# A two-layer transformer forward on one core: the first MLP product turned so that its weights are stationary, and a new order of the first units

## The chip, the cores and the metric

One Trainium2 chip, one of its cores. The metric is the device time of one execution in microseconds (us). The kernel before takes 1918.77 us, the median of 3 runs (1918.5 to 1918.95).

## What is computed

The input `x` is 256 rows of 2048 numbers in float32. It passes through a first block (stick-breaking attention and an MLP with squared ReLU) and then through two layers of a second block (latent attention beside a gated convolution). Only the MLP of the first block and the first product of all are changed:

```python
def rms_norm(x, g):
    xf = x.astype(jnp.float32)
    y = xf * lax.rsqrt(jnp.mean(xf * xf, axis=-1, keepdims=True) + EPS)
    return (y * g.astype(jnp.float32)).astype(x.dtype)

def squared_relu_mlp(h, w_in, w_out):
    return jnp.square(jax.nn.relu(h @ w_in)) @ w_out

hn = rms_norm(h, norm_mix_g[i])
mix = stick_breaking_attention(hn, sb_w_qkv[j], sb_q_norm_g[j], sb_k_norm_g[j], sb_w_o[j])
h = h + mix
h = h + squared_relu_mlp(rms_norm(h, norm_mlp_g[i]), mlp_w_in[i], mlp_w_out[i])
```

`w_in` of the MLP is 2048 x 8192, `w_out` 8192 x 2048. The division of a row by its root mean square (the row's deviation, `rstd`) is a factor per row, so it can be taken out of `h @ w_in`, and, since it is positive and the activation squares it, out of `w_out` as its square.

## The kernel before

**Products in three parts.** TensorE's inputs are rounded (type fp32r). Each operand is therefore split: a high half, rounded, and a low half, the difference. A product is the sum of three matmuls: high by high, low weights by high `x`, high weights by low `x` (L759, L760, L761 in `rows`). `AH` and `AL` hold the two halves of the transposed input of the products `qkv` and `m1` (16 tiles of 128 model dimensions by 256 rows), `BH` and `BL` those of `wo` and the second MLP product.

**Units.** All weights are streamed once. The list `units` holds 648 pieces of up to 128 x 1024 numbers, most of them 256 rows of a matrix by 512 columns, 512 KB. SyncE loads them in the order of the list `items` into five buffers `RAW`. Beside the weights the list holds 192 pieces of `ada_w`, which VectorE alone uses up (`ADA`, L1174). ScalarE rounds a unit to `WH` (L1146), VectorE makes `WL = RAW - WH` (L1177), TensorE then runs 12 matmuls on it. `WH` and `WL` have four buffers (`NH`). `split[step]` says at which step of ScalarE's and VectorE's programs a unit's halves are made: for unit `u` mostly step `u - 4`. A `RAW` buffer is loaded again when its `WL` is made.

**The order.** All engines walk the same list `after[step]`: the side tasks that follow unit `step`, written out by hand. On ScalarE and VectorE a step's tasks stand ahead of the halves of that step, and each engine works its instructions in order. `x_turn(g, i)` transposes two tiles of `x` on TensorE, ScalarE and VectorE then write the high and low halves into `AH` and `AL`. For the first product it is listed at step `i - 2`. `x_square` sums the squares of `x` on ScalarE. `keep_warm` are matmuls on zeros at the start.

**PSUM.** Four banks are two pairs; a chunk of 512 columns of a product accumulates in one pair (bank `t` for the row half `t`), the next chunk in the other. The other four banks `T` are for transposes and small products.

**The MLP.** `m1_units(e)` lists the first product for 1024 hidden columns: two chunks of 512, each of 8 units of 256 rows. `x` is stationary (128 x 128) and 512 columns of weights move; the result has rows of `x` on the partitions. ScalarE evicts it as `RN = relu(rstd * P)` (L926, L927), `hid_turn` transposes it on TensorE (four transposes of 128 x 128 for each half of a chunk, helper `turn` at L496), ScalarE squares it (L935) and rounds it (L939) to `BH`, VectorE makes `BL` (L1177). `m2_units(e)` multiplies these 1024 hidden columns by their rows of `w_out`, 4 chunks of 4 units, and `x_add` (L1201) adds each chunk to `X`; for the last chunk of all `x_end_` does it (L1216). The order is m1(0), then m1(e), m2(e - 1) for e = 1 to 7, then m2(7).

**The start.** The first unit is loaded and split in two halves (`w_first`, `x_first`, L826, L831). TensorE runs four `keep_warm`, the transposes of the first two tiles of `x`, three more `keep_warm`, `x_turn("qkv", 1)`, two more, and then unit 0.

Of the kernel before, what the change touches and what calls it, by code (L numbers as in the profile page):

```python
# [7 lines left out]
F32R = mybir.dt.float32r  # L8
# [4 lines left out]
K = 1024  # L13
# [67 lines left out]
def build(nc, A, out):  # L81
    ctx = ExitStack()
    with ctx:
# [15 lines left out]
        AH = put("AH", [128, 16, 256], F32R)  # L99
        AL = put("AL", [128, 16, 256], F32R)  # L100
# [54 lines left out]
        RN = put("RN", [128, 2, 2, 512], off=oS + 16 * K)  # L155
# [70 lines left out]
        for j in range(4):  # L226
            for kind in range(3):
# [3 lines left out]
                if kind < 2:  # L231
                    after[d].append(("qk_evict", j, kind))
                    after[d + 1].append(("qk_norm", j, kind))
                    after[d + 5].append(("qk_turn", j, kind))
# [19 lines left out]
        def m1_units(e):  # L254
            for c in (2 * e, 2 * e + 1):
# [4 lines left out]
                after[d + 1].append(("hid_turn", c, 0))  # L260
                after[d + 2].append(("hid_turn", c, 1))
# [133 lines left out]
        for u in range(NU):  # L395
            step = held.get(u, u - 2 if u < 3 else max(u - 4, 0))
# [51 lines left out]
        hid_sq, hid_high, hid_low = tally("hid_square"), tally("hid_high"), tally("hid_low")  # L448
# [11 lines left out]
                   lnexp, tn_mask, a_exp, a_mask, bh_high, hid_sq, hid_high, hid_low, pads, tabs, sig, lat_sq, lat_ms, lat_r, lat_high,  # L460
# [26 lines left out]
        def tensor_program(e):  # L487
# [204 lines left out]
            def p_turn(l, c, i):  # L692
# [6 lines left out]
                         hid_turn=hid_turn, h_turn=h_turn, glu=glu, lat_turn=lat_turn, att_turn=att_turn, att_scores=att_scores,  # L699
# [3 lines left out]
            def await_rows(g, k):  # L703
                if (g, k) == ("qkv", 0):
                    pass
                elif g in ("qkv", "m1"):
                    e.wait_ge(*T.emptied(("x_turn", g, k // 2)))
                elif g == "wo":
                    e.wait_ge(*T.emptied(("av", k // 4, k // 2 % 2)))
                elif g[0] == "m2":  # L710
                    e.wait_ge(*hid_low.at(2 * g[1] + k // 4, k // 2 % 2))
# [23 lines left out]
            keep_warm(3)  # L735
            x_turn("qkv", 1)
            keep_warm(2)
            def enter(n):
# [5 lines left out]
                if n:  # L744
                    e.wait_ge(w_low, n + 1)

            def rows(n, k, t):
                u, s = units[n], n % NH
                H, L = low_of[u.g]
# [3 lines left out]
                if n == 0 and t == 0:  # L753
                    e.wait_ge(*T.emptied(("x_first", k)))
                    e.wait_ge(*((w_low, 1) if k else first_l.at(0)))
                wh, wl = WH[:, s, k * u.w:(k + 1) * u.w], WL[:, s, k * u.w:(k + 1) * u.w]
                o = P[:, 2 * u.pair + t, 0:u.w]
                xh, xl = H[:, u.k0 + k, t * 128:(t + 1) * 128], L[:, u.k0 + k, t * 128:(t + 1) * 128]
                e.matmul(o, xh, wh, start=u.first and k == 0, stop=False)  # L759
                e.matmul(o, xh, wl, start=False, stop=False)  # L760
                return e.matmul(o, xl, wh, start=False, stop=u.last and k == u.nk - 1)  # L761

            def side_tasks(n):
                for name, *a in after[n]:
# [1034 lines left out]
```

## Time and profile before

| what | value |
|---|---|
| median of 3 runs | 1918.77 us |
| the profiled execution | 1918.41 us |
| span of it, first to last instruction | 1916.6 us |
| TensorE busy | 1908.9 us (100%), 9030 matmuls |
| loads of stationary tiles (PEld) | 1598.7 us (83%) |
| VectorE busy | 1516.9 us (79%) |
| ScalarE busy | 1045.7 us (55%) |
| DMA read | 441.39 MB, 231 GB/s over the span |
| granted TensorE clock | 1.000 |

In the profile PE is a matmul on TensorE, PEld the load of its stationary tile, DVE VectorE, ACT ScalarE, POOL GpSimd, SP SyncE. Matmuls are pipelined: the duration in a record holds the latency too and overlaps with the next one, so the distance between two starts is another number than the duration. L12 is line 12 of the kernel; a helper's line stands for all who call it.

### The profile page before, as it was taken

The page shows a single profiled execution, that of the slowest core. Times are in us where ns is not written, and L with a number is a line of the kernel's source. Part 1 is how long each engine was busy: PE and PEld are TensorE (multiplying, and loading weights), DVE is VectorE, ACT ScalarE, POOL GpSimd, SP SyncE. Part 2 cuts the span into 40 slices and gives each one's busy share as a digit, 9 for nine tenths or more (in the row PEclk, how much of TensorE's full clock was granted, in tenths as well). Part 3 has the DMA queues.
Part 4 walks back from the last instruction along what each step waited for, and adds up shares of the span by engine and source line. Part 5 has one row for each costly group of instructions (what it writes and reads, how often), then busy time and mean ns, then how long its engine had stood idle before and what let it go on. Part 6 is the DMA issues. An engine that isn't in the chain of part 4 may idle for free.

```text
span 1916.6 us, 24537 instructions
## 1 busy us (share of the span) xinstructions
PE 1908.9 (100%) x9030; PEld 1598.7 (83%) x9030; DVE 1516.9 (79%) x2066; ACT 1045.7 (55%) x1541; POOL 137.3 (7%) x88
## 2 busy tenths in 40 slices
PE   9999999999999999999999999999999999999999
PEld 7888888888888888888888888888888888888887
DVE  5798888777777777777686568888898688888986
ACT  6656556555544444444445455566655555667562
POOL 1232233000000000000000000001100000010000
PEclk9999999999999999999999999999999999999999
DMA  7787877889888898888887556655556466555554
GB/s 260 243 278 241 301 244 249 269 278 315 284 297 286 291 303 283 309 286 296 293 294 250 195 154 181 194 162 162 162 194 195 146 194 174 174 168 160 195 189 143
DMA packets 226410, 445.18 MB, mean 232 GB/s; under 512 B 15883, under 2 KB 57885, under 8 KB 226035
## 3 DMA queue, kind: packets, MB, share of 16 engines
q1 hardware_dynamic: 225875, 443.42, 71.1%
q8 instruction: 72, 1.18, 0.2%
q14 instruction: 47, 0.39, 0.1%
q10 hardware_dynamic: 416, 0.19, 0.0%
HBM read 441.39 MB, written 2.16 MB: 231 GB/s over the span
## 4 chain that ended last, share of the span: by engine, by line
PE 97%; DVE 1%; DMA 1%; ACT 0%; issue 0%; SPq 0%; POOL 0%; ACTq 0%; DVEq 0%
PE P L759 30%; PE P L761 30%; PE P L760 30%; PE P L496 2%; PE P L596 1%; PE P L635 1%; PE P L634 1%; DMA RAW<-in_sb_w_qkv_dram 1%; PE P L620 0%; PE P L556 0%; DVE WL L1177 0%; PE P L642 0%; PE P L535 0%; PE P L536 0%; ACT WH L1146 0%
## 5 line engine op out<-in xcount | busy, mean ns | idle before, releaser
L1177 DVE TENSOR_TENSOR WL<-RAW,WH 128x1024 fp32r<-128x1024 f32 (+1 forms) x649 | 790.4, 1224 | 286.2 <-ACT WH L1146 283.5
L1146 ACT ACTIVATE WH<-RAW 128x1024 fp32r<-128x1024 f32 (+1 forms) x647 | 669.0, 1045 | 523.9 <-PE P L761 336.6
L759 PE MATMUL P<-WH,AH 128*128 128x512 f32 (+1 forms) x1536 | 603.2, 393 | 1.0 <-DVE AL L1174 0.7
L761 PE MATMUL P<-WH,AL 128*128 128x512 f32 (+1 forms) x1536 | 593.8, 387 | 0.0
L760 PE MATMUL P<-WL,AH 128*128 128x512 f32 (+1 forms) x1536 | 592.9, 386 | 0.0
L759 PE MATMUL P<-WH,BH 128*128 128x512 f32 x896 | 352.5, 393 | 0.0
L761 PE MATMUL P<-WH,BL 128*128 128x512 f32 x896 | 349.1, 390 | 0.0
L760 PE MATMUL P<-WL,BH 128*128 128x512 f32 x896 | 348.8, 389 | 0.0
L761 PEld LDWEIGHTS P<-WH,AL 128*128 128x128 f32 x1536 | 288.3, 188 | 58.6
L759 PEld LDWEIGHTS P<-WH,AH 128*128 128x128 f32 x1536 | 288.6, 188 | 57.6 <-DVE AL L1174 1.0
L760 PEld LDWEIGHTS P<-WL,AH 128*128 128x128 f32 x1536 | 288.8, 188 | 54.6
L1174 DVE SCALAR_TENSOR_TENSOR ADA<-RAW,CC,ADA 128x1024 f32<-128x1024 f32 x180 | 237.9, 1322 | 0.1
L1174 DVE SCALAR_TENSOR_TENSOR CA<-UT,DW,CA 128x256 f32<-128x256 f32 x480 | 204.2, 477 | 0.0
L761 PEld LDWEIGHTS P<-WH,BL 128*128 128x128 f32 x896 | 168.2, 188 | 35.5
L759 PEld LDWEIGHTS P<-WH,BH 128*128 128x128 f32 x896 | 168.3, 188 | 34.1
L760 PEld LDWEIGHTS P<-WL,BH 128*128 128x128 f32 x896 | 168.4, 188 | 33.9
L1607 POOL TENSOR_TENSOR ST<-ST,CST 128x4 f32<-128x4 f32 (+3 forms) x36 | 67.1, 1864 | 1504.0 <-DVE ST L1174 911.8
L1201 DVE TENSOR_TENSOR X<-X,P 128x512 f32<-128x512 f32 x70 | 44.8, 682 | 5.4 <-PE P L761 5.3
L1177 DVE TENSOR_TENSOR BL<-FB,BH 128x512 fp32r<-128x512 f32 x32 | 22.1, 692 | 25.2 <-ACT BH L939 25.2
L807 ACT ACTIVATE JX<-X 128x512 f32<-128x512 f32 x32 | 20.2, 631 | 39.6 <-DVE X L1201 21.5
L935 ACT ACTIVATE FB<-P 128x512 f32<-128x512 f32 x32 | 19.1, 598 | 29.0 <-PE P L496 29.0
L1041 ACT ACTIVATE KV<-P,ST 128x128 f32<-128x128 f32 x32 | 9.1, 368 | 33.8 <-DVE ST L1434 33.8
(267 smaller groups left out, 1433.9 us busy)
## 6 DMA issues: line engine op xcount, KB each, us to landing
RAW<-in_ada_w_dram SPq DMA_DIRECT2D x192, 512.0 KB, 5.0
RAW<-in_mlp_w_in_dram SPq DMA_DIRECT2D x128, 512.0 KB, 4.7
RAW<-in_mlp_w_out_dram SPq DMA_DIRECT2D x128, 512.0 KB, 5.3
RAW<-in_sb_w_qkv_dram SPq DMA_DIRECT2D x95, 512.0 KB, 5.3
RAW<-in_w_in_dram SPq DMA_DIRECT2D x80, 512.0 KB, 4.0
RAW<-in_w_in_dram SPq DMA_DIRECT2D x128, 256.0 KB, 3.2
RAW<-in_w_out_dram SPq DMA_DIRECT2D x64, 512.0 KB, 4.5
RAW<-in_sb_w_o_dram SPq DMA_DIRECT2D x32, 512.0 KB, 5.4
```

The costliest lines, as they stand in the source:

```text
L496: m = e.transpose(pb[:, (2 * i + t) * 128:(2 * i + t + 1) * 128], src[:, t, kt * 128:(kt + 1) * 128], IDN)
L596: m = e.matmul(pb[:, k * 128:(k + 1) * 128], X[:, t, (4 * q + k) * 128:(4 * q + k + 1) * 128], DG[:, t, :], start=True, stop=True)
L634: e.matmul(pb[:, o:o + n], TT[:, 0, qs], TT[:, 1, ks], start=True, stop=False)
L759: e.matmul(o, xh, wh, start=u.first and k == 0, stop=False)
L760: e.matmul(o, xh, wl, start=False, stop=False)
L761: return e.matmul(o, xl, wh, start=False, stop=u.last and k == u.nk - 1)
L807: e.activation(scratch, x, ACT.Square, scale=scale, accum_out=total).then_inc(*tally.up(*name))
L1146: e.activation(WH[:, n % NH, 0:size], RAW[:, i % NR, 0:size], ACT.Copy).then_inc(w_high, 1)
L1174: return e.scalar_tensor_tensor(out=o, in0=x, scalar=s, in1=y, op0=op0, op1=op1)
L1177: return e.tensor_tensor(o, x, h.bitcast(F32), ALU.subtract)
L1201: m = e.tensor_tensor(o, o, psum(g, c, t), ALU.add)
L1607: return e.tensor_tensor(o, x, MH.to_broadcast([128, n]), ALU.pow)
```

## The change

- **The first MLP product (`m1`).** A unit is now 512 rows of `w_in` by 256 columns, four row tiles of 128 x 256, still 512 KB. A chunk is 256 hidden columns, of 4 units; there are 32 chunks. In `turned_unit` the weights are stationary, 128 x 128, and `x` moves: `WH` by the high and low halves of `x` side by side (512 columns, `AHL` is now one tile with both), `WL` by the high half (256 columns). A bank holds 128 hidden columns: 256 numbers of high `x` and low weights, 256 of low `x`. `hid_turn` and `RN` are gone, as the result has the hidden columns on the partitions.
- **Its eviction.** ScalarE copies the low parts to `HID`, VectorE adds them to the others, then `max(v, 0) * v` gives the squared ReLU; `hid_split` rounds to `BH` (ScalarE) and makes `BL` (VectorE), once per chunk of 256.
- **Its order.** The first two chunks go in turns, first half of the rows of both, then the second half. `await_rows` waits for two `x_turn` in place of one.
- **The row deviation.** It is left out of the eviction. `rms_square` squares it once, and `x_add` and `x_end_` of the second product multiply by it: `x + P * rstd^2`, one scalar_tensor_tensor in place of a tensor_tensor.
- **The first units.** One `keep_warm` in place of five stands between the first transposes and unit 0. Units 0 to 3 run by part: all products that need the high halves alone, then those with `WL`, then those with `AL`, each behind its own wait. `x_turn("qkv", 1)` and `x_turn("qkv", 2)` are inside units 0 and 1. The halves of units 3 to 9 are made one step later than before (those of unit 4 two steps), `x_square` of the input moves from steps 2 to 5 to steps 4 to 7, `rms` from 5 to 7, and the eviction of the first chunk one step back.

```diff
-                for k in range(0, 16, 2):
-                    unit("m1", c, A["mlp_w_in"][0], k * 128, k, 2, c * 512, 512, k == 0, k == 14)
+            for cs in (((0, 1),) if e == 0 else ()) + tuple((c,) for c in range(4 * e + (2 if e == 0 else 0), 4 * e + 4)):
+                for lo, hi in ((0, 8), (8, 16)):
+                    for c in cs:
+                        for k in range(lo, hi, 4):
+                            unit("m1", c, A["mlp_w_in"][0], k * 128, k, 4, c * 256, 256, k == 0, k == 12)
...
-            step = held.get(u, u - 2 if u < 3 else max(u - 4, 0))
+            step = held.get(u, u - 2 if u < 5 else (u - 3 if u < 9 else max(u - 4, 6)))
...
-            after[2 + c].append(("x_square", "in", c))
-        after[5] += [("rms_part", "in"), ("rms", "in")]
+            after[4 + c].insert(0, ("x_square", "in", c))
+        after[7] += [("rms_part", "in"), ("rms", "in")]
...
-            def hid_turn(c, i):
-                pb = bank(("hid", c, i))
-                e.wait_ge(*emptied("m1", c))
-                turn(pb, RN[:, c % 2, :, :], 0, 2 * i)
-                turn(pb, RN[:, c % 2, :, :], 1, 2 * i + 1).then_inc(*T.filled(("hid", c, i)))
...
-            keep_warm(3)
-            x_turn("qkv", 1)
-            keep_warm(2)
+            keep_warm(1)
...
+            def first_unit():
+                for k in range(2):
+                    e.wait_ge(*((w_high, 1) if k else first_h.at(0)))
+                    e.wait_ge(*x_high.at("first", k))
+                    for t in range(2):
+                        product(0, k, t, 0)
+                    e.wait_ge(*((w_low, 1) if k else first_l.at(0)))
+                    for t in range(2):
+                        product(0, k, t, 1)
+                    e.wait_ge(*T.emptied(("x_first", k)))
+                    for t in range(2):
+                        m = product(0, k, t, 2)
+                    if k == 0:
+                        x_turn("qkv", 1)
+                m.then_inc(unit_done, 1)
+
+            def unit_by_part(n):
+                e.wait_ge(*x_high.at("qkv", n))
+                e.wait_ge(w_high, n + 1)
+                parts = [(k, t) for k in range(2) for t in range(2)]
+                for k, t in parts:
+                    product(n, k, t, 0)
+                if n == 1:
+                    x_turn("qkv", 2)
+                e.wait_ge(w_low, n + 1)
+                for k, t in parts:
+                    product(n, k, t, 1)
+                e.wait_ge(*T.emptied(("x_turn", "qkv", n)))
+                for k, t in parts:
+                    m = product(n, k, t, 2)
+                m.then_inc(unit_done, 1)
+                side_tasks(n)
...
+            def turned_unit(n):
+                u, s = units[n], n % NH
+                for k in range(u.nk):
+                    for i in range(2):
+                        w, o, kt = slice(k * 256 + i * 128, k * 256 + (i + 1) * 128), P[:, 2 * u.pair + i, :], u.k0 + k
+                        last = u.last and k == u.nk - 1
+                        both = lambda: e.matmul(o.rearrange("p (x n) -> p x n", x=2), WH[:, s, w], AHL[:, :, kt, :], start=u.first and k == 0, stop=last, skip_group_check=True)
+                        lower = lambda: e.matmul(o[:, 0:256], WL[:, s, w], AH[:, kt, :], start=False, stop=False, skip_group_check=True)
+                        for f in (lower, both) if last else (both, lower):
+                            m = f()
+                return m
...
-                e.activation(RN[:, c % 2, 0, :], psum("m1", c, 0), ACT.Relu, scale=ST[:, 74:75])
-                m = e.activation(RN[:, c % 2, 1, :], psum("m1", c, 1), ACT.Relu, scale=ST[:, 75:76])
-                m.then_inc(pair_emptied[opened["m1", c][0]], 1)
...
+                e.activation(HID[:, c % 2, :, :], P[:, p:p + 2, 256:512], ACT.Copy).then_inc(*hid_part.up(c))
...
-                    m = e.tensor_tensor(o, o, psum(g, c, t), ALU.add)
+                    m = e.tensor_tensor(o, o, psum(g, c, t), ALU.add) if g == "wo" else fma(o, psum(g, c, t), ST[:, 76 + t:77 + t], o, ALU.mult, ALU.add)
...
+            def hid_evict(c):
+                p = 2 * opened["m1", c][0]
+                v = HID[:, 2 + c % 2, :, :]
+                e.wait_ge(*hid_part.at(c))
+                e.tensor_tensor(v, P[:, p:p + 2, 0:256], HID[:, c % 2, :, :], ALU.add).then_inc(pair_emptied[opened["m1", c][0]], 1)
+                e.wait_ge(*emptied("m1", c))
+                fma(FB[:, c % 2, :], flat(v), 0.0, flat(v), ALU.max, ALU.mult).then_inc(*hid_sq.up(c))
```

## Rows read from the trace of the kernel before

**Rows 1.** The page: TensorE's busy time, and the chain that ended last.
```profile
PE 1908.9 (100%) x9030; PEld 1598.7 (83%) x9030; DVE 1516.9 (79%) x2066; ACT 1045.7 (55%) x1541; POOL 137.3 (7%) x88
...
PE 97%; DVE 1%; DMA 1%; ACT 0%; issue 0%; SPq 0%; POOL 0%; ACTq 0%; DVEq 0%
```
**Rows 2.** Waits of TensorE, whole span: us in total, times, longest.
```profile
PE P L726 <- DVE FB L1594: 1.2, 1, 1.2
...
```
**Rows 3.** Windows: length, busy time of each engine, PEclk, DMA share, GB/s.
```profile
440.00:1040.00 600.00, 600.00 (x2701) 496.56 (x2700) 454.40 (x421) 290.04 (x321) 0.00 (x0) 1.00 0.87 293
1140.00:1200.00 60.00, 60.00 (x285) 49.98 (x284) 51.60 (x91) 33.59 (x47) 0.00 (x0) 1.00 0.60 177
```
**Rows 4.** Timeline of TensorE: start, duration, instruction; the first and thirteenth start.
```profile
700.15 0.39 PE L760 MATMUL P<-WL,BH 128*128 128x512 f32 x1
...
702.87 0.39 PE L760 MATMUL P<-WL,BH 128*128 128x512 f32 x1
```
**Rows 5.** Timeline of TensorE: 320 columns, 21 starts; 384 columns, 11 starts.
```profile
1205.95 0.31 PE L759 MATMUL P<-WH,AH 128*128 128x320 f32 x1
...
1208.88 0.31 PE L761 MATMUL P<-WH,AL 128*128 128x320 f32 x1
...
1245.90 0.34 PE L760 MATMUL P<-WL,QLH 128*128 128x384 f32 x1
...
1247.63 0.33 PE L761 MATMUL P<-WH,QLL 128*128 128x384 f32 x1
```
**Rows 6.** The transposes of RN: group; timeline around the first call, and its loads.
```profile
L496 PE MATMUL P<-CST,RN 128*128 128x128 f32 x128 | 19.1, 271 | 0.0
...
434.45 0.39 PE L761 MATMUL P<-WH,AL 128*128 128x512 f32 x1
434.68 0.60 PE L496 MATMUL P<-CST,RN 128*128 128x128 f32 x4
...
435.35 0.40 PE L760 MATMUL P<-WL,AH 128*128 128x512 f32 x1
...
434.45 0.58 PEld L496 LDWEIGHTS P<-CST,RN 128*128 128x128 f32 x4
435.01 0.19 PEld L759 LDWEIGHTS P<-WH,AH 128*128 128x128 f32 x1
```
**Rows 7.** Groups of VectorE by form: count, busy us, mean ns, idle before.
```profile
L1174 DVE SCALAR_TENSOR_TENSOR ADA<-RAW,CC,ADA 128x1024 f32<-128x1024 f32 x114 | 145.7, 1278 | 0.1
L1201 DVE TENSOR_TENSOR X<-X,P 128x512 f32<-128x512 f32 x48 | 30.7, 682 | 2.5 <-PE P L761 2.4
...
L1174 DVE SCALAR_TENSOR_TENSOR CA<-UT,DW,CA 128x256 f32<-128x256 f32 x480 | 204.2, 477 | 0.0
```
**Rows 8.** Waits of ScalarE from 440 to 1040 us: total, times, longest.
```profile
ACT WH L1146 <- PE P L761: 148.2, 107, 1.7
ACT WH L1146 <- DMA RAW<-in_mlp_w_out_dram: 76.2, 41, 3.3
```
**Rows 9.** Timelines at the first MLP units: fourth unit's first product; last AL.
```profile
418.24 0.48 PE L759 MATMUL P<-WH,AH 128*128 128x512 f32 x1
...
421.93 0.87 DVE L1174 SCALAR_TENSOR_TENSOR AL<-P,VC,AH 128x256 fp32r<-128x256 f32 x2
```
**Rows 10.** Timelines of the start: first products of units 0, 3, 4; halves.
```profile
9.16 0.58 PE L759 MATMUL P<-WH,AH 128*128 128x512 f32 x1
...
20.18 0.50 PE L759 MATMUL P<-WH,AH 128*128 128x512 f32 x1 [0.72 <-DVE AL L1174]
...
23.39 0.48 PE L759 MATMUL P<-WH,AH 128*128 128x512 f32 x1
...
5.91 0.47 ACT L826 ACTIVATE AH<-P,VC 128x256 fp32r<-128x256 f32 x1 [1.49 <-PE P L496]
...
17.02 1.06 ACT L1146 ACTIVATE WH<-RAW 128x1024 fp32r<-128x1024 f32 x1 [1.46 <-DMA RAW<-in_sb_w_qkv_dram]
...
10.56 1.22 DVE L1177 TENSOR_TENSOR WL<-RAW,WH 128x1024 fp32r<-128x1024 f32 x1
...
18.11 1.23 DVE L1177 TENSOR_TENSOR WL<-RAW,WH 128x1024 fp32r<-128x1024 f32 x1 [1.11 <-ACT WH L1146]
```

More of the change, by code:

```diff
@@ L98, in build @@
         oA = at[0]
-        AH = put("AH", [128, 16, 256], F32R)
-        AL = put("AL", [128, 16, 256], F32R)
+        AHL = put("AHL", [128, 2, 16, 256], F32R)
+        AH, AL = AHL[:, 0, :, :], AHL[:, 1, :, :]
         oBH = at[0]
@@ L154, in build @@
         ACL = put("ADL", [128, 2, 1024], F32R, off=oS + 44 * K)
-        RN = put("RN", [128, 2, 2, 512], off=oS + 16 * K)
+        HID = put("HID", [128, 4, 2, 256], off=oS + 16 * K)
         VR = put("VR", [128, 3, 128], off=oS + 24 * K)
@@ L231, in build @@
                 if kind < 2:
-                    after[d].append(("qk_evict", j, kind))
-                    after[d + 1].append(("qk_norm", j, kind))
-                    after[d + 5].append(("qk_turn", j, kind))
+                    o = 1 if (j, kind) == (0, 0) else 0
+                    after[d + o].append(("qk_evict", j, kind))
+                    after[d + 1 + o].append(("qk_norm", j, kind))
+                    after[d + 5 + o].append(("qk_turn", j, kind))
                 else:
@@ L254, in m1_units @@
         def m1_units(e):
-            for c in (2 * e, 2 * e + 1):
-                for k in range(0, 16, 2):
-                    unit("m1", c, A["mlp_w_in"][0], k * 128, k, 2, c * 512, 512, k == 0, k == 14)
+            for cs in (((0, 1),) if e == 0 else ()) + tuple((c,) for c in range(4 * e + (2 if e == 0 else 0), 4 * e + 4)):
[3 more added lines that the diff above has]
+                            unit("m1", c, A["mlp_w_in"][0], k * 128, k, 4, c * 256, 256, k == 0, k == 12)
+            for c in range(4 * e, 4 * e + 4):
                 d = done["m1", c]
                 after[d].append(("hid_evict", c))
-                after[d + 1].append(("hid_turn", c, 0))
-                after[d + 2].append(("hid_turn", c, 1))
+                after[d + 1].append(("hid_split", c))
+            if e == 0:
+                after[done["m1", 2]].append(("rms_square",))
         def m2_units(e):
@@ L703, in await_rows @@
             def await_rows(g, k):
-                if (g, k) == ("qkv", 0):
-                    pass
-                elif g in ("qkv", "m1"):
+                if g == "qkv":
                     e.wait_ge(*T.emptied(("x_turn", g, k // 2)))
+                elif g == "m1":
+                    e.wait_ge(*T.emptied(("x_turn", g, k // 2)))
+                    e.wait_ge(*T.emptied(("x_turn", g, k // 2 + 1)))
                 elif g == "wo":
@@ L734, in tensor_program, with product @@
             x_first(1)
-            keep_warm(3)
-            x_turn("qkv", 1)
-            keep_warm(2)
+            keep_warm(1)
+            def product(n, k, t, part):
+                u, s = units[n], n % NH
+                w = (WH, WL, WH)[part][:, s, k * u.w:(k + 1) * u.w]
+                x = low_of[u.g][part // 2][:, u.k0 + k, t * 128:(t + 1) * 128]
+                return e.matmul(P[:, 2 * u.pair + t, 0:u.w], x, w, start=u.first and k == 0 and part == 0, stop=u.last and k == u.nk - 1 and part == 2)
+            def first_unit():
[29 more added lines that the diff above has]
+                side_tasks(n)
             def enter(n):
@@ L752, in rows @@
                     e.wait_ge(*h_low.at(l, t, kt // 4, kt // 2 % 2 if kt < 4 else 0))
[L753 to L761, printed above, removed]
+                for part in range(3):
+                    m = product(n, k, t, part)
+                return m
+            def turned_unit(n):
+                u, s = units[n], n % NH
+                for k in range(u.nk):
[6 more added lines that the diff above has]
+                            m = f()
+                return m
             def side_tasks(n):
@@ L791, in tensor_program @@
                     enter(n)
-                    for k in range(u.nk):
-                        for t in range(2):
-                            m = rows(n, k, t)
+                    if u.g == "m1":
+                        m = turned_unit(n)
+                    else:
+                        for k in range(u.nk):
+                            for t in range(2):
+                                m = rows(n, k, t)
                     m.then_inc(unit_done, 1)
@@ L1215, in x_end_ @@
                     part = FB[:, t, :]
-                m = e.tensor_tensor(o, o, part, ALU.add)
+                m = fma(o, part, ST[:, 76 + t:77 + t], o, ALU.mult, ALU.add) if g[0] == "m2" else e.tensor_tensor(o, o, part, ALU.add)
                 if g[0] == "m2" and t:
```

55 lines of the change are left out of this document (28 added, 27 removed).

## The prediction

> **What bounds the kernel now.** I read the page first. TensorE is busy for 1908.9 of 1916.6 us and the chain that ended last is 97% TensorE, nearly all of it in the three product lines L759, L760 and L761 [rows 1]. The reader should not stop there, since a busy TensorE may still be a slow one. So I read the waits next: over the whole span the longest thing that TensorE waited for by name is 1.2 us, once, at the very start [rows 2]. The windows confirm it: from 440 to 1040 us, which is the inside of the two MLP products, TensorE is busy 600.00 of 600.00 us with the full granted clock, VectorE 454.40 and ScalarE 290.04, and the DMA engines 0.87 of the time [rows 3]. What sets the end is therefore the number of TensorE instructions and the distance from the start of one to the start of the next. A change pays there, or where TensorE stands still, and nowhere else.
>
> The duration in the groups (about 390 ns for 512 columns) is the latency of one matmul and not its price, as they overlap. The price is read from the starts in the timeline. Twelve 512-column matmuls lie between 700.15 and 702.87 us: 2.72 / 12 = 226.7 ns [rows 4]. Ten of 384 columns lie between 1245.90 and 1247.63: 173 ns. Twenty of 320 columns lie between 1205.95 and 1208.88: 146.5 ns [rows 5]. The three lie on one line: 80.2 ns for 192 columns is 0.417 ns a column, which is one column per cycle at 2.4 GHz, and a constant of 13.3 ns is left at each width. A transpose of 128 columns costs 110 ns: four of them take 0.60 us with one latency of 0.27 us in it, (0.60 - 0.27) / 3 [rows 6].
>
> **The change, part by part.**
>
> *The transposes of the hidden tile go.* Each of the 32 calls of hid_turn puts four transposes of RN into TensorE's stream, 128 in all [rows 6]. Around the first call, the last product before it starts at 434.45 and the second after it at 435.35; two products alone would take 2 x 0.2267 = 0.453 us, so the call costs 0.90 - 0.453 = 0.447 us. 32 x 0.447 = **-14.3 us**, all of it in a stage where TensorE never waits.
>
> *The first MLP product is turned round.* Before, a 128-row tile of weights by 512 hidden columns takes six matmuls of 512 columns: 1536 in all, a third of them in each of the three products. After, weights of 128 x 128 are stationary. For each of 16 row tiles and 64 hidden tiles there is one matmul of 512 columns (WH by the high and low halves of x, side by side) and one of 256 (WL by the high half). The columns are equal, 768 per pair both ways. The instructions are not: 2048 against 1536. At the line above a matmul of 256 columns costs 256 x 0.417 + 13.3 = 120 ns. So 1024 x (226.7 + 120) = 355.0 us against 1536 x 226.7 = 348.2 us: **+6.8 us**. This is the unknown price. No 256-column matmul of this kind is in the trace. It can't be under the 110 ns that the 128-column instructions take, where the load of the stationary tile is what fills the time: their loads follow each other at the same distance, 0.58 us for four with a latency of 0.19 in it, 0.13 at most [rows 6]. It can't be over the 146.5 ns of 320 columns. The ends make 1024 x (226.7 + 110) - 348.2 = -3.4 us and +34.0 us of this term. I take 120, because three points lie on the line and 120 is above the floor of 110, so the load is still covered.
>
> The recorded load lasts 0.19 us [rows 6], which looks as if a 256-column matmul could not hide it; but 320-column matmuls follow each other at 146.5 ns, and if each load took 190 ns of the engine none could follow at less, so that too is a latency. The Trainium skill has a rule against the change (TensorE: Matmul & The Clock Gate, The mechanism): a load of the stationary tile overlaps a matmul in flight only when it goes to another row group of the array. By it the 512 added loads would be paid whole, which is rival 2. The trace disagrees at full tiles: 320-column matmuls at 146.5 ns leave 13 for a load. The same page of the skill (Back-to-back issue gap) puts the constant at 2.5 ns where these rows have 13.3; by 2.5 the term would be an estimated +1.3 us.
>
> *The evictions.* Before, a chunk of 512 hidden columns costs VectorE two splits of 512 elements. After, each chunk of 256 costs an add from PSUM (as L1201, 682 ns), a max-multiply of 512 elements (about 745: the same kind takes 477 for 256 and 1278 for 1024, a third of the way) and the same split [rows 7]. Per round of 32 units (88.9 us) that is 4 x (0.68 + 0.745) = 5.7 us more, and 8 x 0.06 in x_add, which takes the row factor squared: VectorE goes from 0.757 to about 0.82 busy. ScalarE does less, four instructions per 512 columns in place of six. None of this is on TensorE's path, and the cover is this: WL of a unit is begun when the unit four before it has released its buffer, so three units or 8.2 us ahead of use. ScalarE takes 1.06 and VectorE 1.22, which leaves 5.8 us. In most units ScalarE waits for TensorE (107 times, 148 us), 1.4 us each; for a transfer it waits up to 3.3 us, 1.9 later than that, which leaves about 3.9 us [rows 8]. What is newly queued ahead of the split of weights at a chunk's end is ScalarE's copy (0.6, about what VectorE's add of the same size takes) + add 0.68 + max-multiply 0.745 = 2.0 us. 1.9 us stays: **0 us**. The pair of PSUM banks is released about 1.5 us after the chunk and wanted one chunk (11 us) later.
>
> *The transfers.* A unit of mlp_w_in stays 512 KB, but in rows of 1 KB instead of 2 KB. Its price is seen where w_in is read in rows of 1 KB: 177 GB/s at a share of 0.60, so 295 GB/s at a full share, against 293 / 0.87 = 337 in the MLP [rows 3]. A third of the MLP's bytes get 14% dearer: the share goes from 0.87 to 0.91. Still not full, **0 us**. The Trainium skill explains the sign (DMA: Bandwidth & Descriptors, Why small descriptors are slow): about three cycles per packet beside one per 32 B. By it I estimate 2 x 35 against 67 cycles, 4%, where the rows say 14%; either hides.
>
> *rstd squared* is two numbers on VectorE, once. In x_end of the last round the add becomes a scaled add, 0.745 in place of 0.68, and this one is on the path into the next block: +0.06.
>
> *The way from attention to the MLP.* The first two chunks go in turns because the last x_turn comes late: its low half is complete at 421.93 + 0.87 = 422.80. With the new units it is wanted at the sixth one. The fourth begins at 418.24 in both orders, so the sixth at 418.24 + 2 x 2.77 = 423.8 [rows 9]. 1.0 us is left, **0 us**, at worst 1 us.
>
> *The start.* TensorE now begins unit 0 at 9.16, behind five filler matmuls (keep_warm) and the second transposes, and unit 3 begins at 20.18 after a wait for AL [rows 10]. That AL comes late because its x_turn sits on ScalarE behind WH of unit 4, which waits for its transfer until 17.02. After: the high products of unit 0 start at about 6.5 (AH 5.91 + 0.47), its first k tile ends near 8.0, then come the transposes of X and the second k tile to near 9.8. Unit 1 starts when its WH is done, just ahead of 10.56, has its WL at 10.56 + 1.22 = 11.78 and ends 8 x 0.227 = 1.8 later, at 13.6. Unit 2 goes the same way one unit later: its WL near 15.2, its end near 17.1. x_turn of unit 3 now goes ahead of unit 4's WH, so unit 3 runs from 17.5 to 20.2 instead of from 20.18. Unit 4: x_turn on ScalarE to 18.4, WH to 19.5, WL to 20.8; it starts at 20.8 instead of 23.39, and from there TensorE again has more weights than it can use: **-2.6 us**. The bounds: nothing, if a transfer sets the start of every unit; and 23.39 - 19.34 = 4.05 us, as WL of unit 4 ends at 18.11 + 1.23 = 19.34 now and its transfer is not earlier.
>
> **Sum:** -14.3 + 6.8 + 0.06 - 2.6 = -10.0 us. The profiled execution took 1918.41 us for a span of 1916.6; the sum gives 1908.4 for it. The median of the three runs, 1918.77, is 0.36 above that execution, and I put 0.1 of that on: I predict 1908.5 us.
>
> **Rivals.**
> 1. *The matmul of 256 columns is held up by its load.* Place: every second matmul of the first product. For it: 128-column ones take 110 and not the 66.7 ns of the line, so loads do bind somewhere. Against: the floor of 110 is under 120, and the two meet only at 232 columns. At its highest price, 146.5, it adds 27 us: **1935**. It decides from 10.0 / 1024 = 10 ns a matmul, that is from 130 ns. Chance 0.07.
> 2. *Each added load is paid whole*, 512 x 110 = 56 us in place of 6.8: **1958**. Against: 512-column matmuls at 226.7 hold no uncovered load.  Chance 0.02.
> 3. *The MLP gets a wait*: the 1.9 us of cover is used up by dearer transfers and a fuller VectorE, 1 us at each of 32 chunks. For: the DMA share of 0.91. Against: buffers are refilled on VectorE's word and the lead recovers within a unit. **About 1940**, or with a third of the chunks 1919. Chance 0.05.
> 4. *The start gives nothing*, its units wait for transfers or for one another: **1911**. Chance 0.12.
> 5. *The 256-column matmul costs the floor*, 110 ns: 1024 x 10 = 10 us less, **1898**. Chance 0.03.
> 6. The forecast: 0.71, with 1905.5 to 1911 as its own range (start -4.05 to -1, the two seams 1 us).
>
> **How the numbers follow.** Within 0.2% (3.8 us) is about what a measurement of this kernel can't tell from no change. Faster: forecast, 4 and 5, and a little of 3: 0.87. Within: 0.03, from 3 and from a weak 1. Slower: the rest of 1, 2 and 3, 0.10. The range 1902 to 1914 leaves out the far ends of 1, 2, 3 and 5, about 0.15.
>
> **What would show it.** 128 transposes of RN gone and nothing in their place. In the MLP pairs of starts 227 and 120 ns apart; if it is 147 rival 1 holds, if more rival 2. TensorE still busy 600 of 600 us there and no wait for WL. DMA share near 0.91 and VectorE near 0.82. Unit 4's first product near 20.8 us. The forecast is wrong if the second distance is over 130 ns, or if the waits name WL in the MLP.

## The result and the profile after

The changed kernel takes 1914.01 us (median of 11 runs, 1913.19 to 1914.56) against 1918.70 us in the same series: ratio 0.9976, 95% interval 0.9968 to 0.9983. It is faster by 4.7 us, and the prediction had 10.3: 1908.5 us, with a range of 1902 to 1914. The sign was right and less than half of the size was there. Among the series below the kernel before itself lies between 1918.11 and 1918.70, so a few tenths of a microsecond between kernels of different series mean nothing. The step that failed is the price of the turned product, as the rest of this text shows.

The profiled execution has a span of 1912.3 us, 4.3 less than before. The page of the changed kernel, its answer to [rows 1]:

```profile
PE 1905.0 (100%) x9406; PEld 1609.9 (84%) x9406; DVE 1558.5 (81%) x2131; ACT 1027.4 (54%) x1509; POOL 137.0 (7%) x88
...
PE 99%; DVE 0%; ACT 0%; issue 0%; POOL 0%; ACTq 0%; DVEq 0%
```

TensorE is still what sets the end. It runs 376 matmuls more than before: 512 more in the first MLP product, 128 transposes less, and four fillers less, each of which has two records (512 - 128 - 8 = 376). The windows, in the columns of [rows 3]:

```profile
440.00:1040.00 600.00, 600.00 (x3063) 509.91 (x3063) 491.83 (x482) 276.51 (x297) 0.00 (x0) 1.00 0.88 294
```

TensorE is busy 600.00 of 600.00 us again, at the full clock. VectorE has gone from 454.40 to 491.83 us (0.82 busy), ScalarE from 290.04 to 276.51, the DMA share from 0.87 to 0.88. Nothing waits that matters, and yet the stage is slower than forecast. So the time must lie in the distances between the starts of the matmuls. The timeline of TensorE inside the first MLP product (start, duration, instruction):

```profile
454.77 0.40 PE L799 MATMUL P<-AHL,WH 128*128 128x512 f32 x1
455.00 0.28 PE L800 MATMUL P<-AHL,WL 128*128 128x256 f32 x1
455.12 0.40 PE L799 MATMUL P<-AHL,WH 128*128 128x512 f32 x1
455.36 0.28 PE L800 MATMUL P<-AHL,WL 128*128 128x256 f32 x1
455.48 0.40 PE L799 MATMUL P<-AHL,WH 128*128 128x512 f32 x1
...
456.89 0.40 PE L799 MATMUL P<-AHL,WH 128*128 128x512 f32 x1
```

Six pairs lie between 454.77 and 456.89: 353 ns each, where 226.7 + 120 = 346.7 had been forecast. Over the whole stage the mean is 235.5 ns behind a 512-column matmul and 117.0 behind one of 256, 352.5 for both (the expectations below say 352.4). The short matmul is not the dear one: it is even below its line, and the excess sits behind the long one.

Cutting the span at the first product of the MLP and the first of the next block shows where the 4.3 us come from. Their starts, in the kernel before and then in the changed one:

```profile
407.34 0.48 PE L759 MATMUL P<-WH,AH 128*128 128x512 f32 x1
1133.52 0.47 PE L759 MATMUL P<-WH,AH 128*128 128x512 f32 x1
```

```profile
405.90 0.48 PE L799 MATMUL P<-AHL,WH 128*128 128x512 f32 x1
1129.20 0.47 PE L741 MATMUL P<-WH,AHL 128*128 128x512 f32 x1
```

| stage | before | after | difference | forecast |
|---|---|---|---|---|
| start to the first MLP product | 407.34 | 405.90 | -1.4 | -2.6 |
| from there to the next block's first product | 726.19 | 723.30 | -2.9 | -7.5 |
| the rest | 783.05 | 783.10 | +0.05 | 0 |

### The profile page after: what moved, and what is told of

Its sections match the earlier page's. It is cut to its first block, busy times and chain, and to the rows that moved or that the text cites. A ratio compares the mean times of both kernels' runs of the same rounds, so it can differ in the third digit from the quotient of the medians.

```text
span 1912.3 us, 25289 instructions
## 1 busy us (share of the span) xinstructions
PE 1905.0 (100%) x9406; PEld 1609.9 (84%) x9406; DVE 1558.5 (81%) x2131; ACT 1027.4 (54%) x1509; POOL 137.0 (7%) x88
## 4 chain that ended last, share of the span: by engine, by line
PE 99%; DVE 0%; ACT 0%; issue 0%; POOL 0%; ACTq 0%; DVEq 0%
PE P L741 72%; PE P L799 13%; PE P L800 6%; PE P L501 2%; PE P L595 1%; PE P L634 1%; PE P L633 1%; PE P L619 0%; PE P L561 0%; PE P L541 0%; PE P L540 0%; PE P L641 0%; PE P L726 0%; PE P L586 0%; PE P L587 0%; PE P L652 0%
## 5 line engine op out<-in xcount | busy, mean ns | idle before, releaser
L741 PE MATMUL P<-WH,AHL 128*128 128x512 f32 (+1 forms) x2048 | 642.6, 389 | 0.9 <-ACT WH L1187 0.6
L741 PEld LDWEIGHTS P<-WH,AHL 128*128 128x128 f32 x2048 | 382.1, 188 | 76.9 <-issue 1.9
L741 PE MATMUL P<-WL,AHL 128*128 128x512 f32 (+1 forms) x1024 | 392.1, 385 | 0.0
L799 PE MATMUL P<-AHL,WH 128*128 128x512 f32 x1024 | 359.9, 398 | 0.0
L741 PE MATMUL P<-WH,BL 128*128 128x512 f32 x896 | 349.0, 390 | 0.0
L800 PE MATMUL P<-AHL,WL 128*128 128x256 f32 x1024 | 282.3, 281 | 0.0
L799 PEld LDWEIGHTS P<-AHL,WH 128*128 128x128 f32 x1024 | 190.7, 188 | 44.2
L741 PEld LDWEIGHTS P<-WL,AHL 128*128 128x128 f32 x1024 | 192.4, 188 | 35.6 <-DVE WL L1218 0.4
L800 PEld LDWEIGHTS P<-AHL,WL 128*128 128x128 f32 x1024 | 193.4, 189 | 3.1
L1215 DVE SCALAR_TENSOR_TENSOR X<-P,ST,X 128x512 f32<-128x512 f32 x64 | 45.1, 746 | 6.9 <-PE P L741 6.7
L1366 DVE TENSOR_TENSOR HID<-P,HID 128x512 f32<-128x512 f32 x32 | 22.1, 691 | 24.1 <-ACT HID L974 24.1
```

The lines of the kernel that those rows point to most:

```text
L741: return e.matmul(P[:, 2 * u.pair + t, 0:u.w], x, w, start=u.first and k == 0 and part == 0, stop=u.last and k == u.nk - 1 and part == 2)
L799: both = lambda: e.matmul(o.rearrange("p (x n) -> p x n", x=2), WH[:, s, w], AHL[:, :, kt, :], start=u.first and k == 0, stop=last, skip_g ...
L800: lower = lambda: e.matmul(o[:, 0:256], WL[:, s, w], AH[:, kt, :], start=False, stop=False, skip_group_check=True)
L1215: return e.scalar_tensor_tensor(out=o, in0=x, scalar=s, in1=y, op0=op0, op1=op1)
L1366: e.tensor_tensor(v, P[:, p:p + 2, 0:256], HID[:, c % 2, :, :], ALU.add).then_inc(pair_emptied[opened["m1", c][0]], 1)
```

## The experiments

Each was run in one series with the kernel before. For each, "stage" is the time of the second row of the table above. The changed kernel has 723.30.

### Is it the moving operand in two pieces?

```diff
+        AHM = put("AHM", [128, 16, 2, 256], F32R, off=oA)
-                        both = lambda: e.matmul(..., WH[:, s, w], AHL[:, :, kt, :], ...)
+                        both = lambda: e.matmul(o, WH[:, s, w], AHM[:, kt, :, :].rearrange("p x n -> p (x n)"), ...)
```

The splits of `x` for this product write `AHM` in place of `AHL`.

> The changed kernel takes 1914.0 us; in the first MLP product a pair of matmuls (512 and 256 columns) takes 352.4 ns from start to start instead of the 346.7 that the line through 320, 384 and 512 columns gives. Here the two halves of x lie side by side, so that the 512 moving columns are one contiguous run; nothing else changes. Theory A (the load of the next stationary tile is not quite covered by 256 columns): pair stays at 352.4, time 1914.0. Theory B (the moving operand in two pieces costs): pair 346.7, 1024 x 5.7 = 5.8 us less, 1908.2. Theory C (the 256-column matmul adds to the PSUM columns that the one just before it writes): as A.

Measured: 1913.87 us (1913.34 to 1914.41), ratio 0.9976 (0.9966 to 0.9986). Stage 723.29 us, the pair at 352.5 ns as in the changed kernel. Theory B falls: the 512 moving columns cost the same in one run as in two.

### Is it the bank that is written twice running?

```diff
-                        for f in (lower, both) if last else (both, lower):
-                            m = f()
+                    for part in (("lower", "both") if last else ("both", "lower")):
+                        for i in range(2):
...
```

The inner loop runs one matmul of the part into each of the two banks.

> Per row tile the order is both 512-column matmuls (one per bank) and then both 256-column ones, so that no two successive matmuls write the same bank. Theory A: the same two short matmuls per row tile leave a load uncovered, pair average 352.4, time 1914.0. Theory B: the same, 1914.0. Theory C: pair average 346.7, time 1908.2.

Measured: 1910.68 us (1909.96 to 1911.37), ratio 0.9958 (0.9944 to 0.9972). Stage 720.39 us; the mean distance of a matmul is 174.5 ns, so the pair is 349.0. Its timeline has twelve pairs between these two rows:

```profile
453.65 0.40 PE L803 MATMUL P<-AHL,WL 128*128 128x256 f32 x2
...
457.84 0.40 PE L803 MATMUL P<-AHL,WL 128*128 128x256 f32 x2
```

That is neither theory's number: 3.5 of the 5.8 ns of excess are gone. A expected no change and C that all of it would go. But the edit changed two things, the order of the banks and the number of changes of width, and only the later runs tell them apart.

### What does a 256-column matmul cost by itself?

```diff
+                        e.matmul(o[:, 0:256], WH[:, s, w], AH[:, kt, :], start=first, stop=False, ...)
+                        m = e.matmul(o[:, 0:256], WL[:, s, w], AH[:, kt, :], start=False, stop=last, ...)
+                        m = e.matmul(o[:, 256:512], WH[:, s, w], AL[:, kt, :], start=first, stop=last, ...)
```

> The 512-column matmul is split in two of 256 (high x, low x), so the first MLP product is 3072 matmuls of 256 columns, each with its load, all with a contiguous moving operand. This is the price of a 256-column matmul by itself. On the line it is 120 ns, 3 x 120 = 360 per pair against 352.4, so 1914.0 + 1024 x 7.6 ns = 1921.8 us (theory B, by which nothing but the two-piece operand costs extra). Theory A with the whole excess on the short one: 125.7 ns each, 377 per pair, 1939. Theory C (all three parts of a pair write the same bank, two of them the same columns): between the two, 366, 1928.

It opens the accumulation of a bank twice and no longer gives the right sums; the number and the shapes of the instructions are as told. Measured: 1921.46 us (1920.66 to 1921.97), ratio 1.0015 (1.0006 to 1.0024). Its timeline:

```profile
454.83 0.28 PE L800 MATMUL P<-AHL,WL 128*128 128x256 f32 x1
454.95 0.28 PE L801 MATMUL P<-AHL,WH 128*128 128x256 f32 x1
455.07 0.28 PE L799 MATMUL P<-AHL,WH 128*128 128x256 f32 x1
455.19 0.28 PE L800 MATMUL P<-AHL,WL 128*128 128x256 f32 x1
...
456.75 0.28 PE L801 MATMUL P<-AHL,WH 128*128 128x256 f32 x1
```

16 distances in 1.92 us are 120.0 ns each: exactly the line of the prediction. A stream of 256-column matmuls hides its loads, though each matmul has a new stationary tile, three in a row write one bank and two of the three the same columns. Theories A and C fall, and with A the first two rivals of the prediction. What is left is what this stream does not have: a change of width.

### More cover for the load

```diff
-                        lower = lambda: e.matmul(o[:, 0:256], WL[:, s, w], AH[:, kt, :], ...)
+                        lower = lambda: e.matmul(o[:, 0:384], WL[:, s, w], AHL.rearrange("p a b c -> p (a b c)")[:, lo:lo + 384], ...)
```

The sums get columns that don't belong to them; only the time counts here.

> The second matmul of each pair moves 384 columns instead of 256 (128 of them from the neighbouring row tile, added to columns that should not get them), which changes the computation and gives the load more cover. Theory A: with 384 columns the load is covered and the pair is on the line, 226.7 + 173.3 = 400.0 ns. Theories B and C: the excess of 5.7 stays, 405.7 ns. Time: 1914.0 + 1024 x 47.6 ns = 1962.7 by A, 1968.6 by B and C.

Measured: 1974.66 us, one run. The distances are 233.6 ns behind 512 columns and 178.5 behind 384, a pair of 412.0 where the line has 400.0. Ten pairs of its timeline take 4.13 us, each row here being the first of its pair:

```profile
453.70 0.34 PE L801 MATMUL P<-AHL,WL 128*128 128x384 f32 x1
...
457.83 0.34 PE L801 MATMUL P<-AHL,WL 128*128 128x384 f32 x1
```

More cover for the load makes the excess 12 ns instead of 5.8: all three theories are wrong here too. Behind both widths the distance is now above the line (226.7 and 173.3).

### All the long ones of a unit, then all the short ones

The three results above asked for another theory. Two were formed, D and E.

```diff
+                for part in (("lower", "both") if u.last else ("both", "lower")):
+                    for k in ks:
...
+                        for i in range(2):
...
```

Eight of a width now stand in a row, and the banks still alternate from one matmul to the next.

> Per unit first the eight 512-column matmuls, then the eight of 256 columns (the other way round in the last unit of a chunk). The pair takes 352.4 ns in the changed kernel, 349.0 with two long and two short ones in turns, and three short ones alone run at 120.0 each, exactly on the line. Theory D (each change of width between two successive matmuls has a price, (352.4 - 346.7) / 2 = 2.9 ns): two changes per eight pairs leave 0.7 ns, pair 347.4, time 1914.0 - 5.1 = 1908.9 us. Theory E (a change of width puts the stream off the line for some ten matmuls, as a group of transposes does in the kernel before, where the next distances are 231.3, 232.3, 231.0, 227.8, 230.1 instead of 226.7 ns): groups of eight never come back to the line, pair 349 to 350, time 1910.5 to 1911.5 us. If only the bank mattered (theory C, half of which the bank order had shown): the same bank is written by every second matmul, pair 349, 1910.7 us.

Measured: 1910.01 us (1909.47 to 1910.31), ratio 0.9956 (0.9941 to 0.9971). Stage 719.39 us. That is between the two forecasts, nearer E (1910.5 to 1911.5) than D (1908.9); and the third, 1910.7, is not excluded by the time alone. The timeline decides. Rows that repeat a form are merged here, with the start of the first and the end of the last:

```profile
454.13 1.11 PE L804 MATMUL P<-AHL,WL 128*128 128x256 f32 x8
455.08 2.00 PE L802 MATMUL P<-AHL,WH 128*128 128x512 f32 x8
456.92 1.12 PE L804 MATMUL P<-AHL,WL 128*128 128x256 f32 x8
457.87 0.40 PE L802 MATMUL P<-AHL,WH 128*128 128x512 f32 x1
```

From 455.08 to 456.92 eight long ones take 1.84 us, 230 ns each; from 456.92 to 457.87 eight short ones take 0.95 us, 119 each. Taken one by one, over the 89 groups of long ones that follow directly on a short one, the mean distances behind the first, second, ... long matmul are 233.3, 235.8, 228.3, 232.5, 230.9, 226.7, 226.7 and 226.7 ns. Five are off the line and then it is on it, to the tenth of a nanosecond, until the next step. Behind a step from long to short they are 113.4 and 119.1, and from then 120.0. The round costs 27.3 - 7.5 = 20 ns.

The same trace has its own control. Six times the eight long ones of a chunk come behind a 512-column matmul of the second MLP product, with other weights and another operand, but no change of width:

```profile
541.35 1.98 PE L802 MATMUL P<-AHL,WH 128*128 128x512 f32 x8
543.17 1.11 PE L804 MATMUL P<-AHL,WL 128*128 128x256 f32 x8
```

They take 1.82 us and are on the line from the first distance on (226 to 227 ns each). In the changed kernel, where nearly every matmul has another width than the last, the stream never comes back to the line.

### Fewer steps

```diff
-                for part in (("lower", "both") if u.last else ("both", "lower")):
+                for part in (("lower", "both") if u.k0 % 8 else ("both", "lower")):
```

> As m1_by_part, but every second unit begins with the eight 256-column matmuls, so that groups of sixteen of a width stand together and the stream goes from short to long once per two units instead of once per unit. Theory E, now with its size from m1_by_part: behind a step from 256 to 512 columns the next five distances are 235, 235, 228, 232 and 230 ns, 27 ns over the line in all; behind a step from 512 to 256 the next two are 113 and 119, 7.5 ns under it; 20 ns for the round. 32 to 64 rounds fewer: 0.6 to 1.3 us less than m1_by_part's 1910.0, 1908.7 to 1909.4 us. If the excess came from something that is tied to the unit (the semaphore waits at its borders, the other engines' traffic), nothing changes: 1910.0.

The diff is against m1_by_part. A chunk of four units now has two steps from short to long in place of three: 64 in all and at most 96 before.

Measured: 1909.06 us (1908.79 to 1909.33), ratio 0.9951 (0.9937 to 0.9964). It is 0.95 us below m1_by_part's 1910.01, inside the 0.6 to 1.3 of theory E, though the two were timed in different series. The stage is free of that: 718.76, which is 0.63 less, and 32 rounds of 20 ns are 0.64. In its timeline sixteen long ones take 459.86 - 456.20 = 3.66 us, 229 ns each, and sixteen short ones 456.20 - 454.29 = 1.91, 119 each:

```profile
454.29 2.08 PE L804 MATMUL P<-AHL,WL 128*128 128x256 f32 x16
456.20 3.82 PE L802 MATMUL P<-AHL,WH 128*128 128x512 f32 x16
459.86 0.40 PE L804 MATMUL P<-AHL,WL 128*128 128x256 f32 x2
```

### One width, everything else in turns

```diff
-                        lower = lambda: e.matmul(o[:, 0:256], WL[:, s, w], AH[:, kt, :], ...)
+                        lower = lambda: e.matmul(o.rearrange("p (x n) -> p x n", x=2), WL[:, s, w], AHL[:, :, kt, :], ...)
```

> The order of the changed kernel, but the low weights are also multiplied by the low half of x (512 columns, one more product than the reference needs), so that all 2048 matmuls of the first MLP product have one width, while WH and WL, both banks, and the two-piece moving operand alternate as in the changed kernel. Theory E (only a change of width leaves the line): every distance 226.7 ns, pair 453.4, 1024 x (453.4 - 352.4) = 103.4 us more, 2017.4 us. If the alternation of weights, banks or a short cover is what costs, the excess of 5.7 stays: 459.1 per pair, 2023.2 us.

Measured: 2017.07 us, one run; theory E had 2017.4. The timeline, in the order of the changed kernel:

```profile
454.75 0.39 PE L799 MATMUL P<-AHL,WH 128*128 128x512 f32 x1
454.97 0.39 PE L800 MATMUL P<-AHL,WL 128*128 128x512 f32 x1
...
456.56 0.39 PE L799 MATMUL P<-AHL,WH 128*128 128x512 f32 x1
456.79 0.39 PE L800 MATMUL P<-AHL,WL 128*128 128x512 f32 x1
```

Nine distances in 2.04 us, 227 ns each, and 226.9 over the whole stage. The alternation of WH and WL and the same bank twice running cost nothing. What costs is the change of width.

### The transposes alone

```diff
-                e.activation(FB[:, f, :], T.ap(("hid", c, i)), ACT.Square)...
+                e.activation(FB[:, f, :].rearrange("p (t n) -> p t n", t=2), RN[:, c % 2, :, 256 * i:256 * i + 256], ACT.Square)...
```

> The kernel before without the 128 transposes of the hidden tile: ScalarE squares RN directly, so the second product gets untransposed rows, which changes the computation; all other instructions stay. Forecast of the prediction: 32 x 0.447 = 14.3 us less than before, 1918.5 - 14.3 = 1904.2 us. Rival: the transposes were partly covered or something else of the MLP takes their time, 8 us less or below, 1910 us. A little more than 14.3 is possible, since the matmuls behind each group are 0.02 us off the line in all (32 x 0.02 = 0.7): 1903.5.

The second product gets its rows untransposed here, so the numbers are not those of the MLP. Measured: 1902.49 us (1902.34 to 1903.11), ratio 0.9918 (0.9903 to 0.9932): 15.9 us less. The ends of its stage:

```profile
406.62 0.48 PE L759 MATMUL P<-WH,AH 128*128 128x512 f32 x1
1117.43 0.47 PE L759 MATMUL P<-WH,AH 128*128 128x512 f32 x1
```

Stage 1117.43 - 406.62 = 710.81 us, 15.4 less than before. The rest lies in the start, which moves by such amounts between executions: eight kernels with the same new start reach the MLP between 405.07 and 405.94 us. So a group of four transposes costs 0.48 us and not 0.447.

The reason for the difference was in the trace of the kernel before. This is its timeline behind the first group of [rows 6]:

```profile
435.58 0.40 PE L761 MATMUL P<-WH,AL 128*128 128x512 f32 x1
435.82 0.40 PE L759 MATMUL P<-WH,AH 128*128 128x512 f32 x1
436.05 0.39 PE L760 MATMUL P<-WL,AH 128*128 128x512 f32 x1
436.28 0.39 PE L761 MATMUL P<-WH,AL 128*128 128x512 f32 x1
436.51 0.40 PE L759 MATMUL P<-WH,AH 128*128 128x512 f32 x1
436.74 0.39 PE L760 MATMUL P<-WL,AH 128*128 128x512 f32 x1
436.97 0.40 PE L761 MATMUL P<-WH,AL 128*128 128x512 f32 x1
```

Six distances in 1.39 us are 232 ns each, not 226.7. Over the 28 groups that have only weight products behind them, the ten distances from there on hold 35.5 ns more than ten times 226.7. So the group costs 0.447 + 0.036 = 0.483 us, and 32 of them 15.45, which is what the run measured. It was there to be read before any experiment.

### The start

```diff
-            keep_warm(1)
+            keep_warm(3)
+            x_turn("qkv", 1)
+            keep_warm(2)
...
-            step = held.get(u, u - 2 if u < 5 else (u - 3 if u < 9 else max(u - 4, 6)))
+            step = held.get(u, u - 2 if u < 3 else max(u - 4, 0))
```

and likewise `first_unit`, `unit_by_part`, `x_square`, `rms` and the first eviction as before.

> The changed kernel with the first units, the filler matmuls and the steps of the first halves as they were before; the MLP stays changed. By the trace of the changed kernel the new start is worth 407.34 - 405.90 = 1.4 us at the first MLP unit: 1915.4 us. By the prediction it would be 2.6: 1916.6. If the gain at the start is lost again later (a wait that moves): 1914.0.

Measured: 1915.43 us (1915.15 to 1916.15), ratio 0.9984 (0.9974 to 0.9994): 1.4 us above the changed kernel. The new start is worth about 1.4 us and not 2.6 (1.2 by the starts of the MLP in the two traces, 1.7 if each kernel is taken against the kernel before of its own series), and it reaches the end.

Why less? The timelines of the changed kernel, TensorE first, then ScalarE:

```profile
6.52 1.20 PE L741 MATMUL P<-WH,AHL 128*128 128x512 f32 x2
...
8.49 0.60 PE L501 MATMUL P<-CST,X 128*128 128x128 f32 x4
...
11.12 1.15 PE L741 MATMUL P<-WH,AHL 128*128 128x512 f32 x4 [0.63 <-ACT WH L1187]
...
21.75 0.47 PE L741 MATMUL P<-WH,AHL 128*128 128x512 f32 x1
```

```profile
9.19 0.84 ACT L867 ACTIVATE AHL<-P,VC 128x256 fp32r<-128x256 f32 x2 [1.93 <-PE P L501]
9.91 1.06 ACT L1187 ACTIVATE WH<-RAW 128x1024 fp32r<-128x1024 f32 x1
```

The first product starts where it was forecast (6.52 against 6.5), but the transposes of x come at 8.49 instead of 8.0, ScalarE's two pieces of work stand in line behind them, and unit 1 starts at 11.12 instead of 10.5. Unit 4 starts at 21.75 instead of 20.8, so it came 1.6 us earlier than before and not 2.6. A part of this is chance: m1_by_part_turns has the same start, and in its trace the transposes come at 8.13 and unit 1 at 10.75.

> In the changed kernel the transposes of x for unit 1 stand one place earlier (ahead of the low-x matmuls of the first tile, 8.03 instead of 8.49 us) and ScalarE rounds the weights of unit 1 ahead of the x halves of unit 1. Theory: unit 1 started late (11.12 instead of the 10.5 that was forecast) because both pieces of ScalarE's work stood in line behind transposes that came 0.5 us late. Then unit 1 starts near 10.3 and the span is 0.5 to 0.8 us shorter, 1913.3 us. Rival: the transfer of unit 1 lands only near 9 us, and ScalarE's wait for it now holds up the halves of x: no gain, 1914.0, or up to 0.5 us more.

```diff
+                if step == -1:
+                    highs(step)
```

(and the transposes one place earlier). Measured: 1914.64 us (1913.74 to 1915.43), ratio 0.9980 (0.9970 to 0.9989). No gain, as the rival had it, though it is 0.1 us above the rival's bound. ScalarE of this kernel:

```profile
9.53 1.06 ACT L1187 ACTIVATE WH<-RAW 128x1024 fp32r<-128x1024 f32 x1 [2.08 <-DMA RAW<-in_sb_w_qkv_dram]
10.49 0.82 ACT L867 ACTIVATE AHL<-P,VC 128x256 fp32r<-128x256 f32 x2
```

The transfer of unit 1 lands at 9.5 us, and now the halves of x wait behind it. Then the transposes alone were moved, on the best kernel so far:

> m1_by_part_turns (1909.06 us) with the transposes of x for unit 1 ahead of the low-x matmuls of the first tile, ScalarE's order unchanged (start_reordered had changed both and gained nothing, because the transfer of unit 1 landed near 9.5 us and the halves of x stood behind it). Theory: the transposes come 0.45 us earlier, ScalarE's halves of x are done before the transfer lands, unit 1 starts at about 10.6 instead of 11.1: 0.3 to 0.5 us less, 1908.6 us. Rival: the transfer alone sets WH of unit 1, no gain, 1909.1 us.

```diff
+                    if k == 0:
+                        x_turn("qkv", 1)
                     e.wait_ge(*T.emptied(("x_first", k)))
```

Measured: 1908.80 us (1908.52 to 1909.09), ratio 0.9951 (0.9938 to 0.9965). In the trace unit 1 starts at 10.31 instead of 10.75 and the MLP at 404.99 instead of 405.31, as the theory had it. But against m1_by_part_turns (1908.79 to 1909.33) the 0.3 us are not shown: the ranges overlap, and the kernel before was 0.28 us faster in this series too (1918.11 against 1918.39). Both kernels are 9.3 us under the kernel before of their own series.

## Why the prediction was wrong

- **What bounds the kernel.** Right. The end is set by the number of TensorE instructions and the distance of their starts; the differences measured here were found in those distances or at the start.
- **The turned product, +6.8 us.** This is the step that failed. Without transposes the stage takes 710.81 us in the old form and 723.30 in the new: +12.5 us. The column count, the 512 more instructions and the price of a 256-column matmul (120.0 ns in m1_three_short) were right. Wrong was to add the prices of two widths, each read from a stream of one width: "three points lie on the line" is true of each such stream, and none of the rows had two widths in turns. From the distances alone it is 1024 x 352.5 - 348.2 = 12.8 us, so the mixed stream explains the whole term. The bounds of the term, -3.4 to +34.0 us, did hold it. The sign by which the forecast was to be called wrong, a second distance over 130 ns, could not have caught it: the second distance was 117, and no rival spoke of the first, which was 235.5 in place of the 227 that it had asked for. The forecast's own range of 1905.5 to 1911 also asked more of its low end than its terms give: 4.05 at the start in place of 2.6 makes 1907.1.
- **The transposes, -14.3 us.** 15.4 measured, 1.1 more: the matmuls behind a group are off the line too, by 35.5 ns a group. The distances there (231, 236, 228, 233, 231, then 227 in every second group) are nearly those behind a step from 256 to 512 columns. That it is the same effect is likely by this, and not shown.
- **The start, -2.6 us.** 1.4 measured. The chain over x_turn, ScalarE and VectorE was the right one and unit 3 no longer waits behind unit 4's transfer; unit 1 was put 0.6 us too early, and unit 4 0.95.
- **Evictions, transfers, the seams, the squared deviation.** Right at nothing or next to it: no wait for WL in the MLP, VectorE 0.82 as forecast, the DMA share 0.88 where 0.91 was forecast. x_add takes 746 ns (forecast 745) and the max-multiply 692 (forecast 745). The Trainium skill's three cycles per packet (DMA: Bandwidth & Descriptors, Why small descriptors are slow) made rows dearer by an estimated 4%. On a third of the bytes that is an estimated share of 0.88, and 0.88 was measured, where the 14% from the rows of another stage made 0.91.
- **The rivals.** A load without cover (1 and 2) falls with m1_three_short: 120.0 ns a matmul with a load for each. The Trainium skill (TensorE: Matmul & The Clock Gate, The mechanism) has the rule that a load overlaps a matmul in flight only when it goes to another row group. These 120.0 ns at full tiles don't agree with it, as the load recorded for each lasts 192 ns in that trace. No wait came into the MLP (3). The start gave half of what was forecast, so 4, which had nothing, did not hold either.

The sum with the measured terms is -15.4 + 12.5 - 1.4 = -4.3 us, the difference of the two spans. It closes by itself, as its terms are differences of stages of three traces; what checks it are the two sums from distances, 15.45 and 12.8, and old_start.

What stays open is what in TensorE makes the five distances behind a step longer. The runs show when it happens and how much it costs. The bank has no part in it (m1_three_short and m1_all_512 write one bank two or more times running and stay on the line, m1_by_part alternates the banks and leaves it), nor has the layout of the operand, nor the alternation of high and low weights. The load of the stationary tile is not cleared in the same way: more cover did not help and one width hides it, but every matmul of every run has a load of its own, so no run shows a step of width without one. Why 384 and 512 in turns cost 12 ns a pair and 256 and 512 only 5.8 is open too.

## What to carry to other kernels

Read the price of a matmul from the distance of starts, and in a stream with the same mix of widths as the one that is planned; where widths must be mixed, put those of one width together and turn the order round in every second group. A group of transposes costs more than itself, as the next few matmuls are late too: look at the distances behind it before putting a number on its removal.

## What the hardware showed that was not expected

- At the full granted clock (1.00 in every run here), fp32r matmuls of one width follow each other at 0.417 ns a column and 13.3 ns, at 256 (120.0), 320, 384 and 512 columns (226.7), each with its own load.
- Behind a step from 256 to 512 columns the next five distances are 233, 236, 228, 232 and 231 ns instead of 226.7; behind a step down they are 113 and 119 instead of 120.0. One round costs 20 ns, and widths in turns cost 5.8 ns a pair (512 and 256) or 12 (512 and 384).
- Four fp32 transposes inside a stream of 512-column products cost 0.447 us in their place and 0.036 more in the ten distances behind them.
- The same computation in another order of the same 2048 instructions takes 1914.0, 1910.7, 1910.0 or 1909.1 us, which is 4.7, 7.8, 8.4 and 9.3 under the kernel before of the same series.
